# Gated linear attention of a two-layer mixer: sums before levels, and the attention weights written by ScalarE

**Profile.** How to read it: one execution, slowest core, us unless ns; L and a number is a source line. 1 busy time by engine, 2 the same in 40 slices (tenths; PEclk the granted TensorE clock), 3 DMA queues, 4 the chain that set the end, 5 groups by cost and what they waited for, 6 DMA issues and landing times. The chain is left out here.

```text
span 3970.8 us, 53946 instructions
## 1 busy us (share of the span) xinstructions
PE 3708.4 (93%) x20671; PEld 2923.4 (74%) x20671; DVE 1867.5 (47%) x3009; ACT 991.8 (25%) x1845; POOL 1967.3 (50%) x834
## 2 busy tenths in 40 slices
PE   7999999999989998989999999899979999999999
PEld 4777788888877887766667777677767666677877
DVE  3444326546547884254435444645421666653200
ACT  3333212222210001243312222100122555502200
POOL 3333343332335564344454444488744444397886
PEclk9999999999999999999999999999988999999999
DMA  6211221111125453222232222234442333253333
GB/s 207 50 41 46 82 51 49 46 46 49 46 77 119 105 120 96 74 67 56 56 84 59 61 55 54 77 90 101 124 122 56 75 77 80 82 157 80 95 90 90
DMA packets 485324, 316.97 MB, mean 80 GB/s; under 512 B 38185, under 2 KB 456370, under 8 KB 483210
## 3 DMA queue, kind: packets, MB, share of 16 engines
q1 hardware_dynamic: 466080, 287.55, 29.6%
q10 hardware_dynamic: 19050, 26.75, 2.0%
HBM read 281.66 MB, written 32.56 MB: 79 GB/s over the span
## 5 line engine op out<-in xcount | busy, mean ns | idle before, releaser
L962 POOL TENSOR_TENSOR whi<-ring,con 128x1024 fp32r<-128x1024 f32 (+1 forms) x415 | 982.3, 2367 | 1948.5 <-DMA ring<-in_w_in 1484.7
L638 PE MATMUL ps<-xT_parts,whi 128*128 128x512 f32 (+2 forms) x2632 | 1018.9, 387 | 71.3 <-DVE zz L2290 17.2
L638 PE MATMUL ps<-hT_parts,whi 128*128 128x512 f32 (+1 forms) x2864 | 1047.8, 366 | 0.0
L964 POOL TENSOR_TENSOR ring_parts<-ring,whi 128x1024 fp32r<-128x1024 f32 (+1 forms) x415 | 988.1, 2381 | 32.6
L638 PE MATMUL ps<-xT_parts,ring_parts 128*128 128x512 f32 (+2 forms) x2600 | 943.8, 363 | 0.0
L638 PE MATMUL ps<-arena_parts,whi 128*128 128x512 f32 (+1 forms) x2344 | 725.6, 377 | 57.4 <-DVE arena_parts L2322 38.7
L1699 ACT ACTIVATE arena<-ps 128x768 f32<-128x768 f32 (+9 forms) x561 | 291.5, 542 | 1474.2 <-PE ps L638 823.9
L638 PEld LDWEIGHTS ps<-xT_parts,whi 128*128 128x128 f32 (+1 forms) x2632 | 498.8, 190 | 201.2 <-issue 101.3
L638 PEld LDWEIGHTS ps<-hT_parts,whi 128*128 128x128 f32 x2864 | 542.7, 189 | 89.1 <-issue 7.7
L638 PEld LDWEIGHTS ps<-xT_parts,ring_parts 128*128 128x128 f32 (+1 forms) x2600 | 491.8, 189 | 85.6 <-issue 1.4
L638 PEld LDWEIGHTS ps<-arena_parts,whi 128*128 128x128 f32 x2344 | 432.0, 193 | 155.4 <-issue 52.5
(11 more groups left out here) (178 smaller groups left out, 3479.4 us busy)
## 6 DMA issues: line engine op xcount, KB each, us to landing
ring<-in_w_in SPq DMA_DIRECT2D x504, 256.0 KB, 4.0
arena<-in_w_ada SPq DMA_DIRECT2D x64, 256.0 KB, 5.8
ring<-in_w_up SPq DMA_DIRECT2D x64, 256.0 KB, 4.0
ring<-in_w_down SPq DMA_DIRECT2D x64, 256.0 KB, 3.7
ring<-in_w_out SPq DMA_DIRECT2D x48, 256.0 KB, 4.0
gates_kept<-stage ACTq DMA_DIRECT2D x24, 384.0 KB, 4.0
arena<-gates_kept SPq DMA_DIRECT2D x24, 384.0 KB, 3.6
arena<-in_w_ada SPq DMA_DIRECT2D x8, 1024.0 KB, 19.8
```

Of the source, the lines that this page charges most:

```text
L638: return nc.tensor.matmul(o, l, r, start=first, stop=last)
L962: v.tensor_tensor(hi, raw, ones[:, 0:m].unsqueeze(1).to_broadcast([P, kt, m]), ALU.mult).then_inc(w_rounded, 1)
L964: v.tensor_tensor(ringR[:, s, 0:kt, 0:m], raw, hi.bitcast(F32), ALU.subtract).then_inc(w_split, 1)
```

**Starting point.**

- median of three runs: 3970.4 us (3961.73, 3970.4, 3971.5)
- profiled execution, its own time: 3972.6 us
- its span: 3970.8 us
- PE busy: 3708.4 us, 93%
- VectorE (DVE) busy: 1867.5 us, 47%
- ScalarE (ACT) busy: 991.8 us, 25%
- GpSimd (POOL) busy: 1967.3 us, 50%
- mean granted TensorE clock: 0.970

**Task.**

```python
def step(s, inp):
    qc, kc, vc, ac = inp
    bcum = jnp.cumsum(ac, axis=2)
    o_inter = jnp.einsum('bhtd,bhde->bhte', qc * jnp.exp(bcum), s)
    diff = bcum[:, :, :, None, :] - bcum[:, :, None, :, :]
    decay = jnp.exp(jnp.where(mask[:, :, None], diff, -jnp.inf))
    att = jnp.einsum('bhtd,bhsd,bhtsd->bhts', qc, kc, decay)
    o_intra = jnp.einsum('bhts,bhse->bhte', att, vc)
    b_last = bcum[:, :, -1:, :]
    s_new = jnp.exp(b_last[:, :, 0, :])[..., None] * s + jnp.einsum('bhsd,bhse->bhde', kc * jnp.exp(b_last - bcum), vc)
    return s_new, o_inter + o_intra
...
br_c = (_rmsnorm(gla_o, gla_g_l).reshape(b_, t_, GLA_DV) * jax.nn.silu(z_gla)) @ w_br_gla_l
g_a, g_b, g_c = jnp.split(jax.nn.sigmoid(mg + b_gate_l), N_BRANCH, axis=-1)
```

**Change tried.** The sums of a unit are made ahead of its levels, and their exponentials too, each with a semaphore of its own. The decayed keys and queries are made first and signalled (`kd_ready`); the products with the levels follow (`lq_ready`). The three writes of the attention weights move from VectorE to ScalarE, where they stand in program order between the exponentials of the next unit and the reading of a finished tile. VectorE does the `z` product of a finished tile before the state update of the unit before, instead of after it. Four semaphores are shared between two uses that are far apart in time.

```diff
--- before
+++ after
...
+        ada_or_gate_in = [sem(f"ada_or_gate_in{k}") for k in range(4)]
+        ada_in = [sem(f"ada_in{k}") for k in range(4)] + ada_or_gate_in
...
-        gin2_landed = [sem(f"gin2_landed{j}") for j in range(4)]
...
@@ -1359,22 +1361,25 @@
 
                     def exponents(j):
 
-                        d, t, full = units[j][:3]
-
-                        pe.wait_ge(qk_ready, u0 + j)
+                        d, t, full, _, f = units[j]
+
+                        pe.wait_ge(kd_ready, u0 + j)
                         pe.wait_ge(kN_ready, u0 + j)
                         pe.wait_ge(la_ready, hh * 2 + d + 1)
-                        if full:
-                            for h in range(2):
-                                for c, rows in enumerate((slice(0, 64), slice(64, P))):
-                                    mm(gE_half[c], gla_parts[h][rows, d, t], sums_part[rows, d, 0:LEVEL_COLS], h == 0, h == 1)
                         for h in range(2):
                             last = mm(bank(4, 2 * P), gla_parts[h][:, d, t], sums_part[:, d, LEVEL_COLS:SUM_COLS], h == 0, h == 1)
                         last.then_inc(sum_done, 1)
+                        if full:
+                            pe.wait_ge(lq_ready, f0 + f)
+                            for h in range(2):
+                                for c, rows in enumerate((slice(0, 64), slice(64, P))):
+                                    last = mm(gE_half[c], gla_parts[h][rows, d, t], sums_part[rows, d, 0:LEVEL_COLS], h == 0, h == 1)
+                                    if h == 1:
+                                        last.then_inc(lev_done, 1)
 
                     def keys(j):
 
-                        pe.wait_ge(qk_ready, u0 + j + 1)
+                        pe.wait_ge(kd_ready, u0 + j + 1)
 
                         nc.tensor.transpose(kturn, gkE[:, j % 2, 7 * P:8 * P], ident).then_inc(k_turned, 1)
 
@@ -1383,8 +1388,9 @@
                         d, t, full, _, f = units[j]
                         if full:
 
+                            pe.wait_ge(lq_ready, f0 + f + 1)
                             pe.wait_ge(masked, f0 + f)
-                            pe.wait_ge(att_ready, f0 + f)
+                            pe.wait_ge(att_ready, 3 * (f0 + f))
                             halves = [slice(0, 64), slice(64, P)]
                             keys_of = [gkE[:, j % 2, lv * P:(lv + 1) * P] for lv in range(LEVELS)]
                             queries_of = [gqE[:, j % 3, lv * P:(lv + 1) * P] for lv in range(LEVELS)]
@@ -1403,7 +1409,7 @@
                         if full:
 
                             pe.wait_ge(s_ready, u0 + j)
-                            pe.wait_ge(att_ready, f0 + f + 1)
+                            pe.wait_ge(att_ready, 3 * (f0 + f + 1))
                             pe.wait_ge(o_read, f0 + f)
                             for v in range(2):
                                 mm(bank(7, DV)[:, v * P:(v + 1) * P], gS[:, d, v * P:(v + 1) * P], gqE[:, j % 3, 7 * P:8 * P],
@@ -1432,7 +1438,8 @@
                             outputs(j - 1)
                     if not last_head:
 
-                        pe.wait_ge(qk_ready, u0 + NU)
+                        pe.wait_ge(kd_ready, u0 + NU)
+                        pe.wait_ge(lq_ready, f0 + nf)
                         pe.wait_ge(gate_tanh, gates_out[0] + sum(b is not None for b in fills))
                         pe.wait_ge(zz_done, z_out[0] + sum(b is None for b in fills))
                         turned_tile(hP, n)
@@ -1962,6 +1969,7 @@
                     last_head = i + 1 == GHEADS
                     hh = i + GHEADS * l
                     u0 = hh * NU
+                    f0 = i * nf + F_BASE[l]
                     fillers, edges = gla_fillers(l, i), fill_edges(l, i)
                     room = 1 if n == ALL else 2
                     filled = [0]
@@ -2000,11 +2008,25 @@
                     release(do(gk, pair(p), ACT.Copy))
 
                     def exponentials(j):
+                        full, _, f = units[j][2:]
                         act.wait_ge(sum_done, u0 + j + 1)
-                        if units[j][2]:
-                            own(do(gE_levels, gE_levels, ACT.Exp))
-                            own.settle()
                         do(gE_sums, gE_sums, ACT.Exp).then_inc(e_ready, 1)
+                        if full:
+                            act.wait_ge(lev_done, 2 * (f0 + f + 1))
+                            do(gE_levels, gE_levels, ACT.Exp).then_inc(lev_ready, 1)
+
+                    def weights_of_keys(j):
+
+                        d, t, full, _, f = units[j]
+                        if not full:
+                            return
+                        own_rows, other_rows = slice(64 * d, 64 * d + 64), slice(64 * (1 - d), 64 * (1 - d) + 64)
+                        act.wait_ge(att_sum, f0 + f + 1)
+
+                        act.wait_ge(o_done, f0 + max(f - 1, 0))
+                        do(gatt[:, f % 2, own_rows], gdiag, ACT.Copy, scale=blk[:, 64 * d:64 * d + 1]).then_inc(att_ready, 1)
+                        do(gatt[other_rows, f % 2, other_rows], gdiag[other_rows], ACT.Copy).then_inc(att_ready, 1)
+                        do(gatt[own_rows, f % 2, other_rows], bank(6, 64)[own_rows], ACT.Copy).then_inc(att_ready, 1)
 
                     exponentials(0)
                     for j in range(NU):
@@ -2014,6 +2036,7 @@
                         do(gkN[:, j % 2], kturn, ACT.Copy).then_inc(kN_ready, 1)
                         if j + 1 < NU:
                             exponentials(j + 1)
+                        weights_of_keys(j)
                         fill_out(j + 1)
 
                     act.wait_ge(s_done, u0 + NU)
@@ -2593,16 +2616,22 @@
                         dve.wait_ge(s_ready, u0 + max(j - 2, 0))
                         dve.wait_ge(k_turned, u0 + max(j - 1, 0))
                         e = 0 if d else P - 1
-                        own(v.tensor_copy(gdec[:, j % 3:j % 3 + 1], gE_sums[:, 0, e:e + 1]))
                         tokens = slice(t * P, (t + 1) * P)
+                        own(v.tensor_tensor(gkE[:, j % 2, 7 * P:8 * P], gE_sums[:, 1], gk[:, tokens], ALU.mult))
                         if full:
-                            for dst, x in ((gqE[:, j % 3], gq), (gkE[:, j % 2], gk)):
+                            own(v.tensor_tensor(gqE[:, j % 3, 7 * P:8 * P], gE_sums[:, 0], gq[:, tokens], ALU.mult))
+                        own.settle()
+                        v.tensor_copy(gdec[:, j % 3:j % 3 + 1], gE_sums[:, 0, e:e + 1]).then_inc(kd_ready, 1)
+                        if full:
+                            dve.wait_ge(lev_ready, f0 + units[j][4] + 1)
+                            def by_levels(dst, x):
                                 x = x[:, tokens].rearrange("p (c t) -> p c t", c=2).unsqueeze(2).to_broadcast([P, 2, LEVELS, 64])
-                                own(v.tensor_tensor(dst[:, 0:2 * LEVEL_COLS].rearrange("p (l c t) -> p c l t", l=LEVELS, c=2),
-                                                    gE_levels.rearrange("p c (l t) -> p c l t", l=LEVELS), x, ALU.mult))
-                            own(v.tensor_tensor(gqE[:, j % 3, 7 * P:8 * P], gE_sums[:, 0], gq[:, tokens], ALU.mult))
-                        ins = v.tensor_tensor(gkE[:, j % 2, 7 * P:8 * P], gE_sums[:, 1], gk[:, tokens], ALU.mult)
-                        ins.then_inc(qk_ready, 1)
+                                return v.tensor_tensor(dst[:, 0:2 * LEVEL_COLS].rearrange("p (l c t) -> p c l t", l=LEVELS, c=2),
+                                                       gE_levels.rearrange("p c (l t) -> p c l t", l=LEVELS), x, ALU.mult)
+
+                            own(by_levels(gqE[:, j % 3], gq))
+                            own.settle()
+                            by_levels(gkE[:, j % 2], gk).then_inc(lq_ready, 1)
 
                     def mask(j):
                         d, t, full, seen, f = units[j]
@@ -2610,19 +2639,10 @@
                             return
                         dve.wait_ge(att_done, f0 + f + 1)
 
-                        dve.wait_ge(att_ready, f0 + f)
+                        dve.wait_ge(att_ready, 3 * (f0 + f))
                         v.tensor_tensor(gam, bank(5, LEVEL_COLS), pairs[:, d], ALU.mult).then_inc(masked, 1)
                         dve.wait_ge(masked, f0 + f + 1)
-                        own(v.tensor_reduce(gdiag, gam.rearrange("p (l t) -> p t l", l=LEVELS), AX.X, ALU.add))
-                        own.settle()
-
-                        dve.wait_ge(o_done, f0 + max(f - 1, 0))
-                        own(v.tensor_tensor(gatt[:, f % 2].rearrange("p (c t) -> p c t", c=2),
-                                            gdiag.unsqueeze(1).to_broadcast([P, 2, 64]),
-                                            blk.rearrange("p (c t) -> p c t", c=2), ALU.mult))
-                        own.settle()
-                        rows, cols = slice(64 * d, 64 * d + 64), slice(64 * (1 - d), 64 * (1 - d) + 64)
```

(15 more changed lines are left out.)

**Estimate beforehand.** The prediction took TensorE, busy 93% of the span, as the bound. About 13 us (first layer) and about 19 us (second), less a few us of saved waits, made about +30 us: 4000 us, range 3960 to 4024.

**After the run.** The kernel now needs 0.52% more time.

The changed kernel takes 3985.0 us (median of 5 runs, 3984.3 to 3991.0) beside 3966.8 us for the kernel before (5 runs): ratio 1.0052, 95% interval 1.0037 to 1.0066. It is slower by about 18 us.

The account below looks back on a forecast made before the run.

Parts of the forecast that it names:

- Small waits are all there is to win: TensorE's waits the change aims at: 17.2 us on z products, 14.7 us on attention weights; all gone, about 3938 us.
- First layer, 0.8 us for each of 16 gate tiles: First layer: a gate's tanh follows level sum and three writes (0.7 us), 0.8 us late; 16 tiles, about 13 us.
- The z tiles break even: At the z tiles, the later tanh eats what the earlier z product saves.
- Second layer, 0.6 us for a full unit: Second layer: turned keys' copy 1.2 us late, partly hidden; 0.6 us for each of 32 full units, about 19 us.
- The sum: Whole kernel: about +30 us, giving 4000 us; slower by over 0.3% was given 0.68.
- The other side: VectorE runs ahead, ScalarE never holds a tile or keys, most waits vanish: about 3945 us; faster by over 0.3%: 0.18.

**Why the prediction was right, and where its sum was off.**

The change made the kernel slower because three small writes were put into ScalarE's list ahead of things that TensorE waits for: the reading of a finished tile, and the next copy of the turned (transposed) keys. With the writes given back to VectorE and all else of the change kept, the kernel took 3923.0 us instead of 3985.0; with the writes left on ScalarE but placed behind the reading of a finished tile and behind the next copy of the turned keys, 3921.4 us. The writes alone, put into the kernel before, took it from 3967.9 to 4045.1 us. So it is not the engine that does the writes but their place in its list that costs about 62 us, and the rest of the change gains about 45 us (3967.9 to 3923.0). By construction the two add up to the loss of some 17 us, so the sum is no check on them.

The traces say where both lie. Added up over the eight heads, from the first to the last transpose of the turned keys in each, in us; the loss to the clock is an estimate, length times (1 - granted clock):

```
                      first layer                  second layer
                      length  idle  lost to clock  length  idle  lost to clock
before                 371.6  17.2       8.5        264.4  17.5      10.2
changed                382.1  33.6      10.2        271.6  28.0      10.2
weights on VectorE     348.8   9.8       1.7        239.3   5.8       3.4
writes behind keys     347.2   9.7       0.0        233.1   2.6       0.0
```

*Small waits are all there is to win.* The prediction put the possible gain at two waits of TensorE, 17.2 us for z products and 14.7 us for attention weights, and took most of it as eaten. This step failed: without the misplaced writes the rest is worth 45 us, and waits are less than half of it. From the kernel before to the one with the writes on VectorE the length falls by 48 us: 19 us are idle time, and among it are the 7.4 us that the transposes waited for the decayed keys, a wait that the prediction left out. About 14 us are the clock, by the estimate above. The remaining 15 us are busy time, and they fit the six products of a unit's sums and levels. First unit of the first head, the kernel before and the one with the writes on VectorE:

```profile
582.91 1.11 PE L638 MATMUL ps<-con_parts,arena_parts 64*128 64x448 f32 x6
```

```profile
581.13 1.00 PE L640 MATMUL ps<-con_parts,arena_parts 128*128 128x256 f32 x6
```

From the start of the product ahead of these six to the start of the one behind them it is 1.25 us in the kernel before (582.70 to 583.95) and 1.05 us with the sums ahead of the levels (581.01 to 582.06); 0.2 us in each of 76 such groups is 15 us. In the kernel before with the writes alone moved, which has the old order, it is 1.25 us again. Why the new order is shorter stays open. The times between the transposes of successive units show the same by units (us, worked out from their starts; first head of the first layer, third head of the second; both have 12 units):

```
first layer    before                6.7 12.0  7.9 10.1  8.0  8.0  8.0  8.0  7.9  8.0  8.0
               changed               6.4 13.8  7.7  9.6  7.7  8.8  7.7  8.8  7.7  8.8  7.7
               weights on VectorE    6.4  9.8  7.7  8.6  7.7  7.7  7.7  7.7  7.7  7.7  7.7
second layer   before                3.1  3.9  3.6  6.0  6.0  6.7  6.5  6.5  9.8  6.5  9.7
               changed               3.1  3.9  3.6  4.4  5.4  9.2  7.0  8.2  7.0  8.2  7.0
               weights on VectorE    3.1  3.9  3.6  4.4  5.4  6.9  6.3  6.3  6.3  6.3  6.3
               writes behind keys    3.1  3.9  3.6  4.4  5.4  6.9  6.3  6.3  6.3  6.3  6.3
```

With the writes on VectorE the plain units of the first layer are shorter than before by 0.2 to 0.3 us, the two z units by 1.5 to 2.2 us, and in the second layer the fourth and fifth intervals by 0.6 to 1.6 us, where the decayed keys now come ahead of the products with the levels. In this head the units of 9.7 and 9.8 us are gone too; in the last head one of 11.9 us stands. None of this was priced. How the 45 us divide between the order of sums and levels, the early keys and the earlier z product was not tried one by one.

*First layer, 0.8 us for each of 16 gate tiles.* The prediction had a gate's tanh wait for the level sum and the three writes, 0.8 us late. Right in mechanism and size: TensorE's stop after such a tile is 0.81 us, and the unit takes 8.8 us instead of 8.0. The writes took 0.87 us and not 0.7. In the first layer this is the smaller part, though: beside the kernel with the writes on VectorE the layer's heads are 33 us longer, of which about 10 us are these stops (12 of the 16 lie inside the units), 14 us the waits for the z products (23.9 against 9.8 us) and about 8 us the clock.

*The z tiles break even.* The prediction had the later tanh eat what the earlier z product saves. Wrong for the first z tile of a head in the first layer (12.0 us before, 13.8 us changed in the first head), and the prediction did not see the table load. The first tanh of a head is preceded by a load of 1.28 us, which ran unseen in ScalarE's idle time before (from 585.38, with 1.85 us left until the tanh); behind the writes it lies on the path, and TensorE's stop there is 4.35 us against 1.87 us with the writes on VectorE. After the longer stop the granted clock was 0.50 between 591.20 and 594.50, after the shorter one 1.00. So of the 4.0 us between the units of 13.8 and 9.8 us, 2.5 us are the longer stop and about 1.6 us the clock (3.30 x (1 - 0.50), an estimate). The Trainium skill, "ScalarE: Activation LUTs", section What ACT_TABLE_LOAD costs, gives 1283 ns for the load, which the trace has, and a drain of about 1380 ns beside it; here the load follows the last write within 0.01 us and the tanh follows the load within 0.02 us, so no such drain shows.

*Second layer, 0.6 us for a full unit.* The prediction had the copy of the turned keys 1.2 us late behind the writes, half of it hidden. Right in mechanism: the copy comes late and the next sums wait for it. The size was about half of what it is. Beside the kernel with the writes on VectorE, the third head's seven intervals from the fifth to the eleventh cost (5.4 + 9.2 + 7.0 + 8.2 + 7.0 + 8.2 + 7.0) - (5.4 + 6.9 + 6.3 + 6.3 + 6.3 + 6.3 + 6.3) = 8.2 us, over 1 us for a unit; a unit with a tile costs 1.9 us, since its tanh (0.69 us) and the issue of a store (0.33 us) stand between the writes and the copy as well. The prediction had priced the writes and left the rest at "more".

*The sum.* +30 us was forecast and +18 us measured. That the forecast came so close is luck in part, because two terms were both too small and of opposite sign: the cost of the order, about 62 us where some 32 us were put, and the gain of the rest, about 45 us where a few us were put.

*The other side.* The prediction named a VectorE that runs ahead far enough for ScalarE never to hold anything up, at 3945 us. That did not happen by itself, since the writes follow VectorE's level sum in every full unit. With the writes placed behind the copy, ScalarE no longer holds up the tiles or the keys, and the time is 3921.4 us.

That an instruction of ScalarE waiting for its semaphore holds back the ready ones behind it shows in the changed kernel: in one unit of the second layer the transpose of the keys ran at 2393.77, and ScalarE's copy of it only at 2396.02, behind the writes and the tanh. The Trainium skill, "PSUM — Partial Sum Buffer", section Engine vs sequencer instructions, calls the queues of ScalarE, VectorE and GpSimd strict FIFO; the trace agrees.

**What to carry to other kernels.**

When work is moved to an engine that is mostly idle (25% busy here), read its list around the new place: everything behind an instruction that waits late becomes late too, however short the instruction is. Put a late-fed write behind the reads and copies that the bounding engine is about to need; exchanging two lines was worth 44 us here, and a third 20 us more. Look also for what ran unseen in the idle time of that place, such as a table load (1.28 us here), and compare the granted clock beside the waits: about 15 of the 62 us, by the estimate above, stood in no wait.

**What the runs showed of the hardware beyond that.**

VectorE's first write of the weights, a product of two tiles in SBUF, has a median of 0.29 us, but took up to 2.30 us in the kernel before. All 22 of the 80 that took over 0.4 us began while an operation of GpSimd ran, and ended about 0.15 us after it. Timeline of the kernel before, second layer:

```profile
2387.93 2.35 POOL L964 TENSOR_TENSOR ring_parts<-ring,whi 128x1024 fp32r<-128x1024 f32 x1
...
2388.12 2.30 DVE L2620 TENSOR_TENSOR arena<-arena,con 128x128 f32<-128x128 f32 x1
...
2390.84 0.96 PE L638 MATMUL ps<-arena 128*64 128x64 f32 x19 [1.66 <-DVE arena L2625]
```

VectorE's write (L2620) ended at 2390.42 and GpSimd's operation (L964) at 2390.28, and TensorE had waited 1.66 us for the copy behind it (L2625), the last of the weights. Over 80 such writes the kernel before spent 55.4 us, where 80 times 0.292 us would be 23.4. The products beside it that read a tile from PSUM did not stretch (1078 to 1082 ns for all 160 products with the levels). The Trainium skill, "SBUF — State Buffer", section SBUF: two separate sides, says that a VectorE operation with two SBUF inputs and a GpSimd operation that reads SBUF take one port pair in turn, and the later one waits; the trace agrees. With the writes on ScalarE this wait is gone (0.22 to 0.35 us for all 240 writes), which is the good side of the move. On the path it was worth little: with the writes back on VectorE 30 of the 80 are stretched (59.4 us in all, and TensorE waits 8.6 us for the weights), yet the kernel takes 3923.0 us, beside 3921.4 us with the writes late in ScalarE's list. The stop of 1.66 us also shows in TensorE's clock. Stretches of the kernel before (bounds in us, length, busy us and number of instructions of PE, PEld, DVE, ACT and POOL, granted clock, DMA share, GB/s):

```profile
2386.00:2390.80 4.80, 3.18 (x21) 2.16 (x19) 4.67 (x8) 1.55 (x3) 4.20 (x2) 1.00 0.00 0
2390.80:2392.40 1.60, 1.56 (x31) 1.48 (x31) 1.40 (x4) 0.00 (x0) 0.00 (x0) 0.64 0.00 0
2392.40:2394.60 2.20, 2.20 (x6) 1.80 (x6) 2.20 (x5) 0.00 (x0) 0.00 (x0) 0.50 0.00 0
2394.60:2397.00 2.40, 2.40 (x17) 2.05 (x15) 1.68 (x4) 0.69 (x1) 0.00 (x0) 0.99 0.00 0
```

Until 2390.80, with the stop at its end, the granted clock is 1.00 (2.4 GHz). After it the clock falls, to 0.50 (1.2 GHz) between 2392.40 and 2394.60, and TensorE, busy all that time, does six products there; then it is 0.99 again. So a stop of 1.66 us was followed by a loss of about the same size at the lower clock (1.60 x (1 - 0.64) + 2.20 x (1 - 0.50) = 1.7 us, an estimate), which no wait shows. Not every stop is followed by this: after the one of 1.87 us behind the first z tile of a head, in the kernel with the writes on VectorE, the granted clock stayed at 1.00.
